# Attention scores with both masks first and heads alternating; RWKV inverse norm spread by ScalarE and transposed

**Profile.** One profiled execution on the slowest core, in us unless ns is written; L12 is line 12 of the kernel. 1 busy time (PEld: TensorE's weight loads), 2 busy tenths in 40 slices (PEclk: granted clock), 3 DMA queues, 4 the chain that ended last, 5 costly groups with the idle time before them and its releaser, 6 DMA issues.

```text
span 2362.8 us, 64229 instructions; the slowest of 8 cores (2337.9 to 2362.8 us)
## 1 busy us (share of the span) xinstructions
PE 2060.6 (87%) x22996; PEld 1200.4 (51%) x23179; DVE 1274.1 (54%) x2111; ACT 980.9 (42%) x2243; POOL 620.6 (26%) x804
## 2 busy tenths in 40 slices
PE   2799999888478899898999997769999999999998
PEld 1455444443235666566656665535444455555443
DVE  3475665787456777677777875424334422222222
ACT  5466566555235665556556553301122321111111
POOL 0244222343222443444344442200101021111000
PEclk9999999999778998899999996659899999999999
DMA  9822513531210001341010006332333265454132
GB/s 234 184 106 105 118 47 63 134 103 47 73 35 24 27 10 33 38 66 32 23 30 16 18 10 124 80 67 55 107 113 76 83 110 58 54 55 53 63 108 89
DMA packets 152178, 169.69 MB, mean 72 GB/s; under 512 B 74524, under 2 KB 120220, under 8 KB 151232
## 3 DMA queue, kind: packets, MB, share of 16 engines
q1 hardware_dynamic: 66848, 122.27, 15.8%
q0 software_dynamic: 85024, 43.29, 15.0%
HBM read 157.95 MB, written 50.88 MB: 88 GB/s over the span
## 4 chain that ended last, share of the span: by engine, by line
PE 65%; DVE 14%; issue 9%; ACT 5%; POOL 3%; DMA 2%; DVEq 1%; SPq 0%; ACTq 0%; POOLq 0%
PE ps L1261 25%; PE ps L2681 13%; PE ps L2559 8%; PE ps L2724 7%; PE ps L477 4%; DVE t_nr L750 3%; PE ps L2544 2%; POOL t_kb L707 2%; ACT t_Pq L639 2%; DMA t_Axst<-x 1%; PE ps L2328 1%; DVE t_t2k L736 1%; DVE t_oq L787 1%; DVE t_t1k L735 1%; PE ps L1649 1%
## 5 line engine op out<-in xcount | busy, mean ns | idle before, releaser
L1261 PE MATMUL ps<-t_hc,t_Wr 128*128 128x512 bf16 (+1 forms) x804 | 197.9, 391 | 26.9 <-DMA t_bo<-bo 12.5
L477 PE MATMUL ps<-t_W,t_hT 128*128 128x512 bf16 x736 | 181.5, 395 | 12.5 <-issue 5.2
L2783 DVE TENSOR_TENSOR t_actT<-t_sgl,ps 128x410 bf16<-128x410 f32 (+1 forms) x110 | 64.1, 583 | 232.0 <-PE ps L2681 232.0
L2681 PE MATMUL ps<-t_hF,t_WG 128*128 128x410 bf16 (+1 forms) x880 | 170.9, 336 | 0.0
L2681 PE MATMUL ps<-t_hF,t_WU 128*128 128x410 bf16 (+1 forms) x880 | 170.9, 336 | 0.0
L639 ACT ACTIVATE t_Pq<-ps,t_nm 128x256 bf16<-128x256 f32 (+1 forms) x384 | 158.6, 442 | 22.1 <-DVE t_mx L758 14.6
L2724 PE MATMUL ps<-t_Wd,t_actT 128*128 128x512 bf16 (+1 forms) x733 | 160.7, 379 | 0.9 <-issue 0.2
L648 ACT COPY t_Pk<-ps 128x1024 bf16<-128x1024 bf16 (+1 forms) x96 | 82.5, 859 | 178.6 <-PE ps L526 178.6
L2733 ACT ACTIVATE t_sgl<-ps 128x410 f32<-128x410 f32 (+1 forms) x110 | 56.3, 512 | 238.3 <-PE ps L2681 238.3
L1261 PEld LDWEIGHTS ps<-t_hc,t_Wr 128*128 128x128 bf16 (+1 forms) x864 | 78.8, 100 | 112.1 <-issue 33.1
L1926 DVE TENSOR_TENSOR t_NW<-ps,t_NW 128x512 bf16<-128x512 f32 x128 | 88.4, 691 | 80.3 <-ACT t_NW L1862 65.6
(11 more groups left out here) (362 smaller groups left out, 4433.4 us busy)
## 6 DMA issues: line engine op xcount, KB each, us to landing
t_hc<-hT_scr SPq DMA_DIRECT2D x12, 1024.0 KB, 7.3
kv_p<-t_kv SPq DMA_DIRECT2D x21, 512.0 KB, 2.7
num_scr<-t_nr SPq DMA_DIRECT2D x32, 264.0 KB, 3.0
t_nr<-num_scr SPq DMA_DIRECT2D x16, 528.0 KB, 3.7
t_Axst<-x SPq DMA_DIRECT2D x16, 512.0 KB, 10.7
t_Rx<-x SPq DMA_DIRECT2D x16, 512.0 KB, 4.0
x_scr<-t_Rx SPq DMA_DIRECT2D x16, 512.0 KB, 2.8
t_Yx<-x_scr SPq DMA_DIRECT2D x16, 512.0 KB, 4.1
```

What stands on the lines that cost most here:

```text
L477: ins = pe.matmul(pb[M1_ if j == 1 else M0_], lhsT=hT[:, kc, tok0:tok0 + d * 127 + 1:d], rhs=W3[k % 2][j][:, kc, :], start=(kc == 0), stop ...
L1261: return pe.matmul(out, lhsT=lhsT, rhs=rhs, start=start, stop=stop, skip_group_check=True)
L2681: ins = pe.matmul(pb[2 * (k % 2) + j][:, 0:n_], lhsT=W[f % 2][:, kc, :], rhs=hF[:, kc, hc0:hc0 + n_], start=(kc == 0), stop=(kc == 7), ski ...
```

**Timings so far.**

- median of 3 runs: 2362.8 us (2355.67 to 2552.96)
- profiled execution: 2364.36 us, span of its slowest core 2362.8 us (cores 2337.9 to 2362.8)
- busy shares: TensorE 87%, VectorE 54%, ScalarE 42%, GpSimd 26%
- attention stage (about 90 to 640 us): 90 to 350 us: TensorE 235.90 of 260 us, VectorE 166.07, ScalarE 166.25, clock 0.99
- same, 350 to 640 us: TensorE 234.25 of 290 us, VectorE 203.91, ScalarE 157.45, clock 0.92
- RWKV stage: 1000 to 1290 us: TensorE 265.77 of 290 us, VectorE 225.32, ScalarE 164.50, clock 0.92

**Computes.**

```python
# attention, per group and block of 128 queries: 256 keys (the block before and its own)
s = jnp.einsum('bgnqhd,bgnkhd->bgnhqk', qb, kb) * HEAD_DIM ** -0.5
p, lse = masked_softmax(s, valid[:, None])
o = jnp.einsum('bgnhqk,bgnkhd->bgnqhd', p, vb)
...
# RWKV: the key is normalised per head (16 heads of 64 channels)
kk = heads(k * lw['k_k'])
kk = kk / jnp.maximum(jnp.sqrt(jnp.sum(kk * kk, axis=-1, keepdims=True)), 1e-12)
...
def step(S, inp):
    r_t, w_t, k_t, v_t, kk_t, a_t = inp
    sa = jnp.einsum('bhij,bhj->bhi', S, -kk_t)
    S = (S * w_t[:, :, None, :] + sa[..., None] * (kk_t * a_t)[:, :, None, :]
         + v_t[..., None] * k_t[:, :, None, :])
    return S, jnp.einsum('bhij,bhj->bhi', S, r_t)
```

**Patch.** In each half of a block's scores, both mask matmuls now come first, and the four score matmuls alternate between the two heads of a pair (rows 0 to 63 and 64 to 127), where before each bank had its mask and its two score matmuls in turn. In the RWKV stage, the eight float32 matmuls that multiply a broadcast column of the inverse with the identity are replaced by a ScalarE copy, which repeats the inverse of each head over 64 columns of a 128x512 float32 tile (the tile of the squared key, which is free by then), and by four float32 transposes of that tile. The waits follow: the copy waits for the inverse and for the sums, the transposes wait for the copy, the next floor waits for the copy and the next square for the transposes.

```diff
@@ -502,15 +502,16 @@
                     pe.wait_ge(d_bmask, 16)
             if b:
                 pe.wait_ge(*BA.to("exp", b - 1, u))
+            banks = [pb[4 + 2 * u + hp].rearrange("p (j k) -> p j k", j=2) for hp in range(2)]
             for hp in range(2):
-                bank = pb[4 + 2 * u + hp].rearrange("p (j k) -> p j k", j=2)
-                rows = slice(hp * 64, (hp + 1) * 64)
-                pe.matmul(bank[:, :, c0:256], lhsT=identb[:], rhs=amask[:, :, c0:256], start=True, stop=False, skip_group_check=True)
-                for j in range(2):
-                    p_ = 2 * u + j
+                pe.matmul(banks[hp][:, :, c0:256], lhsT=identb[:], rhs=amask[:, :, c0:256], start=True, stop=False, skip_group_check=True)
+            for j in range(2):
+                p_ = 2 * u + j
+                for hp in range(2):
+                    rows = slice(hp * 64, (hp + 1) * 64)
                     keys = QK[rows, 4 + p_, :, :]
                     keys = keys[:, own:own + 1, :] if c0 else keys[:, prev:own + 1, :] if own else keys[:, 3::-3, :]
-                    ins = pe.matmul(bank[:, j, c0:256], lhsT=QK[rows, p_, own, :], rhs=keys, start=False, stop=(j == 1), skip_group_check=True)
+                    ins = pe.matmul(banks[hp][:, j, c0:256], lhsT=QK[rows, p_, own, :], rhs=keys, start=False, stop=(j == 1), skip_group_check=True)
             ins.then_inc(*BP.by("S", b, u))
 
         def B_PT_pe(pe, b, u):
@@ -1383,14 +1384,13 @@
             def norm_rows(e):
                 if not 0 <= e < NU:
                     return
-                pe.wait_ge(*DV.to("dinv", e))
+                pe.wait_ge(*DA.to("dsp", e))
                 if e >= 4:
                     pe.wait_ge(*DA.to("BKE", e - 4))
                 else:
                     pe.wait_ge(*DA.to("decT", e))
                 for b_ in range(4):
-                    for hp in range(2):
-                        ins = mm(pb[E1][hv(hp), b_ * 128:(b_ + 1) * 128], dinv[:, 2 * b_ + hp:2 * b_ + hp + 1].broadcast_to([128, 64]), ident[:])
+                    ins = pe.transpose(pb[E1][:, b_ * 128:(b_ + 1) * 128], kk2[:, b_ * 128:(b_ + 1) * 128], ident[:])
                 ins.then_inc(*DP.by("D2", e))
 
             def grams(p, src, key):
@@ -1773,8 +1773,15 @@
                 hh, _, a_, _ = unit(e)
                 a.wait_ge(*DV.to("mk", e))
                 if e:
-                    a.wait_ge(*DP.to("ss", e - 1))
+                    a.wait_ge(*DP.to("D2", e - 1))
                 a.activation(out=kk2[:], in_=kq[:], func=AF.Square, scale=cols8[:, 2, 4 * hh + a_:4 * hh + a_ + 1]).then_inc(*DA.by("kk2", e))
+
+            def inverse_spread(e):
+                if not 0 <= e < NU:
+                    return
+                a.wait_ge(*DV.to("dinv", e))
+                a.wait_ge(*DP.to("ss", e))
+                a.copy(out=kk2[:].rearrange("p (g c) -> p g c", g=8), in_=dinv[:].unsqueeze(2).broadcast_to([128, 8, 64])).then_inc(*DA.by("dsp", e))
 
             def decay_tanh(e):
                 if not 0 <= e < NU:
@@ -1901,6 +1908,7 @@
                 low_scaled(t, 2)
                 gamma_end(t - 1)
                 gamma_inv(t - 1)
+                inverse_spread(t - 1)
                 evac_N(t - 5, 4)
                 evac_L(t - 5, 4)
                 evac_y(t - 6)
@@ -2044,7 +2052,7 @@
                     return
                 v.wait_ge(*DP.to("ss", e))
                 if e:
-                    v.wait_ge(*DP.to("D2", e - 1))
+                    v.wait_ge(*DA.to("dsp", e - 1))
                 v.tensor_scalar(out=dinv[:], in0=pb[C1][:, 256:264], scalar1=1e-24, scalar2=None, op0=ALU.max).then_inc(*DV.by("dmx", e))
 
             def norm_inverse(e):
```

**Predicted.** The prediction took TensorE's queue as nearly full but not everywhere the path: it alternates with other engines in attention and carries most of the RWKV chain. 2363 - 15 (scores) - 26 (norm) = 2322 us, 8 in 10 between 2298 and 2350.

**After the run.** Change in run time: -0.49%.

The changed kernel takes 2358.43 us (median of 16 runs) against 2365.46 us of the kernel before in the same sessions. The ratio of comparable runs is 0.9951, with an interval from 0.9932 to 0.9970: half a per cent faster, where 1.7% was forecast, and outside the forecast range of 2298 to 2350 us. (The medians and the ratio differ a little, since the ratio leaves disturbed runs out.)

What follows compares the result with a forecast made beforehand.

Steps and rivals of the forecast that it cites:

- 15 us from the scores: Attention scores: 20 to 35 us of TensorE time saved over 96 half blocks, about half on the path, so 15 us.
- 26 us from the norm: RWKV norm: about 1.1 us saved in each of 32 units, 35 us in all, counted as 26 us.
- about half lies on the path: Attention scores: of 20 to 35 us TensorE time saved, about half was taken to shorten the kernel, 15 us.
- the excess of 0.11 us per 512 columns: Scores: read as the price of 128-row to 64-row changes; two instead of four per half block saves 0.2 of 1.28 us.
- another 0.2 us: Scores: further saving per half block if matmuls on different row halves overlap, 0.2 us.
- a saving of 0.8 to 1.3 us in each unit: RWKV norm: four float32 transposes at 0.6 us replace eight matmuls at 1.43 to 1.9 us, about 1.1 us saved.
- the copy fits: RWKV norm: ScalarE, idle for 2.02 us before its next cast, has room for the 0.59 us copy.
- some units: RWKV norm: units where the copy is less well placed, for which 35 us was counted as 26 us.
- The rival of the forecast: RWKV: late inverse makes the copy delay casts and transposes 1.2 us per unit, 38 us; kernel 2375 us, no separate chance.
- Its other half: Attention: the scores give nothing back because the softmax chain sets the pace; part of the 2375 us case, no separate chance.

**Why the prediction was wrong.**

The direction was right and the size was not. Forecast were 15 us from the scores and 26 us from the norm, 41 us and 2322 us in all; the kernel went from 2365.5 to 2358.4 us, ratio 0.9951, and the mean span of the eight cores fell by 13.1 us. Two steps failed. The norm's term was too large: with the norm change alone the mean span was 5.2 us shorter, where 26 were forecast. And "about half lies on the path" was wrong for the scores: with their new order alone the kernel took 0.9966 of before and the mean span was 4.5 us shorter, where 15 were forecast, although TensorE saved 35 us on them.

**Main cause.** Two gains of about 10 us each arrived (9.8 us in attention blocks 16 to 31, 10.9 us in RWKV units 4 to 31, where 26 us were forecast for the norm), and two stages gave back about 6 us each (6.3 us in attention blocks 32 to 47, 6.2 us in the first four RWKV units). The first loss is TensorE's clock: with shorter score work every one of blocks 35 to 42 has a stretch at 1.2 GHz, where a third had one before, and the time at 1.2 GHz between 350 and 605 us went from 22.0 to 48.3 us. With the old score order in those blocks alone the loss in them was gone (191.4 us against 198.2, half clock 29.2 us). With six useless matmuls put into TensorE's 1.6 us wait of each block the kernel took 2332.43 us, 0.9873 of before, and the blocks took 188.2 us. More work took less time, with the clock at 1.00 over the block read (and half-clock time down to 12.4 us), so it is the clock that took the gain. Of the 6.3 us, 3.5 came back between block 47 and the first RWKV unit (60.7 us against 64.2 before); what shortens that stretch was not taken apart. Both together, from the start of block 32 to that unit, took 256.1 us before, 258.9 us with the change and 247.5 us with the waits filled. The second loss comes with the ScalarE copy, which lies on the path while the pipeline fills: with the old matmuls in those four units they took 76.9 us again, as before, instead of 83.1.

**Scores: the cost per half block was right.** The forecast read the excess of 0.11 us per 512 columns as a price of going between the 128-row and the 64-row form, hoped for half of those changes to go, and counted another 0.2 us if matmuls on different row halves overlap. A half block went from 1.28 to 0.85 us, so both terms came true, and over all blocks TensorE spent 35 us less on the scores, as forecast at most. The Trainium skill, TensorEngine Tiling (Array Packing), Key Properties, says that changing the tiling mode drains TensorE; the trace agrees, with 0.32 us for 512 columns beside a change and 0.21 us without. The Trainium skill also says (TensorE: Matmul & The Clock Gate, Part 3) that matmuls in different row groups run at the same time; the trace agrees, with 0.33 us for four matmuls of 256 columns that took 0.64 us in turn.

**Scores: "about half lies on the path" was a mean over three different stages, and the wrong step.** TensorE's time on the scores fell by 10.3, 12.7 and 12.2 us in the three. In blocks 0 to 15 this gives nothing: the kernel with the norm change alone, and so with the old scores, has the same 152.9 us. There a block of 9.0 us is a closed chain of VectorE's rope and maximum, GpSimd's sum and the projection, and VectorE starts its maximum right after the rope whether the scores came 0.3 us sooner or not (0.59 us after the start of the rope's second half before and after). In blocks 16 to 31, from which the share was read, the gain is 9.8 us. In blocks 32 to 47 VectorE also merges the groups. With the waits filled, and so at full clock, blocks 35 to 42 take 12.4 to 13.2 us each, as they did before wherever the clock stayed up (12.3 to 13.2 us): TensorE's shorter scores do not shorten them. Before, a third of these blocks (21 of 64 on the eight cores) had a stretch at half clock and took 13.8 to 14.3 us; after, all had one and took 13.4 to 14.1 us, most of them about 13.6. The half-clock stretch lay in the same place of four blocks in a row, on the projection after the wait, which is on the path: 2.50 us to the next start where it takes about 1.7 us at full clock. The Trainium skill, TensorE: Matmul & The Clock Gate, section on HAM oscillation, describes a loop whose wait lowers the clock again in every pass. These blocks show the same, with clock 0.50 in each of the four stretches read; but in the page's example the wait is longer than the work of a pass, and here the longest wait read is 1.68 us in a block of 13.6 us. The forecast's range did not allow for the clock at all.

**Norm: the eight matmuls were priced at half clock and the transposes at full clock.** The forecast took 1.43 to 1.9 us for the eight matmuls and 0.6 us for four transposes, so a saving of 0.8 to 1.3 us in each unit. It did not take the granted clock of these stretches into account. The row of the transposes (1017.76 to 1018.35 us) lay at clock 1.00, and that of 1.43 us (744.02 to 745.45) at 0.69. Here is the clock in the kernel before for the row of 1.9 us (1001.90 to 1003.90) and for another unit:

```profile
1100.60:1101.60 1.00, 1.00 (x23) 0.86 (x17) 0.35 (x2) 0.96 (x2) 0.00 (x0) 1.00 0.00 0
1001.90:1003.90 2.00, 2.00 (x23) 1.62 (x20) 0.69 (x1) 0.69 (x2) 0.00 (x0) 0.50 0.00 0
```

```profile
1100.65 1.09 PE L1261 MATMUL ps<-t_ident,t_dinv 128*64 128x128 f32 x16
1101.67 0.31 PE L1261 MATMUL ps<-t_Vt,t_G 64*64 64x64 bf16 x8
```

At full clock the matmuls hold TensorE for 1.02 us (1100.65 to 1101.67), at half clock 1.90 us; the transposes 0.59 us by 1.04 us (1049.95 to 1050.99 in the changed kernel). Like beside like, the saving is 0.43 us at 2.4 GHz and 0.86 us at 1.2 GHz, not 0.8 to 1.3 us. Summed over units 4 to 31, the time from their start to the next load fell from 41.5 to 23.7 us on the mean of the cores, 0.64 us a unit where 1.1 was forecast, and the time in front of them, from the load before, rose from 5.0 to 9.6 us. That is a net 13.2 us, and the stage is 10.9 us shorter, give or take the 4 us by which it scatters. So TensorE's time did turn into kernel time there nearly one for one; the term was about twice too large.

**Norm: the copy fits in the steady units, as forecast, and costs time in the first four.** The forecast allowed for "some units" less well placed, without a price. Those units are short of other work, and TensorE already waited 3.04 us for the inverse in unit 2. There the copy comes on top: 0.6 us of its own, its hand-overs, and the exponentials ahead of it in ScalarE's queue. Moving it ahead of them gave back 1.5 of the 6.2 us in these units. What the other 4.7 us are made of beside the copy's 0.6 us per unit was not taken apart.

**The rival of the forecast**, that the copy delays the two casts before inversion step 5 in every unit, did not happen: in the unit read, the cast after the copy began 0.14 us after the end of its matmuls, as in the kernel before, and units 4 to 31 are shorter in every kernel that has the copy. Its other half, that the scores give nothing back because another chain sets the pace, held in attention blocks 0 to 15, and in blocks 35 to 42 where the clock stayed up.

**What to carry to other kernels.**

Look at the granted clock of the very stretch from which a duration is taken, and compare durations at the same clock: the same eight matmuls took 1.02 and 1.90 us here. Before shortening work on TensorE, ask for each stage what its period is: where another engine sets it, the time saved becomes TensorE's idle time, and where such idle time sits in front of work on the path it can lower the clock for that work and cost more than it saved. And a hand-over to another engine that costs nothing in a full pipeline can cost time in the units that fill it, here 1.5 us in each of four.

**What was not expected of the hardware.**

- Useless work made the kernel faster: six 512-column matmuls in each of 14 blocks, 1.3 us a block, took the ratio from 0.9951 to 0.9873 and the half-clock time from 48.3 to 12.4 us.
- No wait read in a block of 13.6 us was longer than 1.68 us (the others were 0.36, 0.56 and 0.22 us), and yet a stretch at 1.2 GHz came in every block from 35 to 42, on all eight cores (0.90 or 0.91 mean clock between 350 and 605 us, 0.94 to 0.98 before).
- Blocks that had taken 12.3 to 14.3 us settled on one period of about 13.6 us, and fell to 12.4 to 13.2 us when the wait was filled; a steady period can hold a clock effect and not only a chain of work.
